# Reordering the delta stage: z products ahead of the turning, decay rows ahead of the next iteration

**Profiler page.** The page is one execution under the profiler, slowest core; times in us unless marked ns, Lnnn a source line. Parts: engine busy times, 40 slices in busy tenths (PEclk is TensorE's granted clock), DMA queues, the critical chain, the costliest instruction groups (busy, mean ns, idle before and its releaser), DMA issues.

```text
span 1039.1 us, 14423 instructions
## 1 busy us (share of the span) xinstructions
PE 969.8 (93%) x5405; PEld 805.6 (78%) x5405; DVE 590.2 (57%) x989; ACT 524.4 (50%) x912; POOL 23.2 (2%) x47
## 2 busy tenths in 40 slices
PE   5999998888889989999999899979999899999998
PEld 5989877777777867888888679966667688888876
DVE  5757864555555565555544667245663555555455
ACT  6644655555556346444444475134663644444453
POOL 5000000000000000000000000000000000000000
PEclk9999999999999999999999999977999899999999
DMA  9940221111111547777555554230002365655553
GB/s 315 301 158 2 87 76 41 41 42 41 41 42 61 185 137 227 222 243 228 172 193 175 183 170 155 82 122 1 1 1 81 122 180 184 197 169 180 182 163 121
DMA packets 105753, 138.27 MB, mean 133 GB/s; under 512 B 4569, under 2 KB 76514, under 8 KB 105698
## 3 DMA queue, kind: packets, MB, share of 16 engines
q1 hardware_dynamic: 103200, 130.04, 39.1%
q0 software_dynamic: 2160, 7.36, 2.1%
q10 hardware_dynamic: 338, 0.12, 0.0%
HBM read 136.45 MB, written 1.05 MB: 132 GB/s over the span
## 4 chain that ended last, share of the span: by engine, by line
PE 77%; ACT 9%; DVE 9%; issue 3%; DMA 1%; ACTq 0%; SPq 0%; DVEq 0%
PE ps L483 15%; PE ps L485 15%; PE ps L484 15%; PE ps L462 4%; PE ps L467 4%; DVE w_lo L1477 4%; PE ps L469 4%; PE ps L468 4%; ACT w_hi L1046 3%; PE ps L694 2%; PE ps L955 2%; PE ps L712 2%; PE ps L995 2%; PE ps L919 1%; PE ps L951 1%
## 5 line engine op out<-in xcount | busy, mean ns | idle before, releaser
L1477 DVE TENSOR_TENSOR w_lo<-w_raw,w_hi 128x2048 fp32r<-128x2048 f32 (+2 forms) x107 | 236.7, 2212 | 214.5 <-ACT w_hi L1046 214.4
L1046 ACT ACTIVATE w_hi<-w_raw 128x2048 fp32r<-128x2048 f32 (+2 forms) x107 | 197.8, 1848 | 216.4 <-PE ps L485 158.8
L483 PE MATMUL ps<-w_hi,x_hi 128*128 128x512 f32 x480 | 194.9, 406 | 13.7 <-DVE x_lo L1498 5.0
L485 PE MATMUL ps<-w_hi,x_lo 128*128 128x512 f32 x480 | 189.0, 394 | 0.0
L484 PE MATMUL ps<-w_lo,x_hi 128*128 128x512 f32 x480 | 188.4, 392 | 0.0
L483 PEld LDWEIGHTS ps<-w_hi,x_hi 128*128 128x128 f32 x480 | 91.0, 190 | 36.4 <-DVE w_lo L1477 9.4
L485 PEld LDWEIGHTS ps<-w_hi,x_lo 128*128 128x128 f32 x480 | 90.8, 189 | 19.8
L484 PEld LDWEIGHTS ps<-w_lo,x_hi 128*128 128x128 f32 x480 | 91.2, 190 | 16.9
L467 PE MATMUL ps<-x_hi,w_hi 128*128 128x256 f32 x320 | 91.7, 287 | 0.6 <-DVE w_lo L1511 0.6
L468 PE MATMUL ps<-x_lo,w_hi 128*128 128x256 f32 x320 | 90.5, 283 | 0.0
L469 PE MATMUL ps<-x_hi,w_lo 128*128 128x256 f32 x320 | 90.5, 283 | 0.0
(11 more groups left out here) (310 smaller groups left out, 1534.4 us busy)
## 6 DMA issues: line engine op xcount, KB each, us to landing
w_raw<-in_ffn_w_in SPq DMA_DIRECT2D x88, 512.0 KB, 4.6
w_raw<-in_ffn_w_out SPq DMA_DIRECT2D x40, 512.0 KB, 3.9
w_raw<-in_gdn_w_in SPq DMA_DIRECT2D x28, 512.0 KB, 4.8
gdn<-in_gdn_w_in SPq DMA_DIRECT2D x20, 512.0 KB, 8.8
w_raw<-in_gdn_w_out SPq DMA_DIRECT2D x16, 512.0 KB, 4.4
w_raw<-in_ple_w_gate SPq DMA_DIRECT2D x16, 512.0 KB, 4.6
w_raw<-in_kv_w SPq DMA_DIRECT2D x12, 512.0 KB, 4.4
qkvT<-in_cmp_w POOLq DMA_DIRECT2D x8, 512.0 KB, 5.3
```

The costliest lines, as they stand in the source:

```text
L483: mm(o, hi, w_h, start=first and kk == 0, stop=False, skip_group_check=True)
L485: return mm(o, lo, w_h, start=False, stop=end and kk == n - 1, skip_group_check=True)
L1046: A(whi[:, q, 0:n], ring_raw(u) if stage == "qkv" else raw[:, q, 0:n], ACT.Copy).then_inc(S["hi_done"], 1)
L1477: V.tensor_tensor(wlo[:, q, 0:n], ring_raw(u) if stage == "qkv" else raw[:, q, 0:n], whi[:, q, 0:n], ALU.subtract).then_inc(S["lo_done"], 1)
```

**Starting point.**

| what | value |
|---|---|
| median of 3 runs | 1037.79 us (1036.33 to 1038.69) |
| profiled execution, own time | 1040.99 us |
| span of its profile | 1039.1 us |
| granted TensorE clock, mean | 0.983 |
| PE busy | 969.8 us (93%) |
| DVE busy | 590.2 us (57%) |
| ACT busy | 524.4 us (50%) |
| 150 to 300 us: PE busy in each 50 us | 43.50, 43.88, 43.33 us |

**Task.**

```python
proj = h @ w_in                       # q, k, v (convolved, SiLU), z, beta, a
a_mat = where(strict, (kb @ k.T) * decay, 0) + eye
sol = triangular_solve(a_mat, concat([v * beta, kb * exp(gcum)]))   # unit lower triangular
qk = (q @ k.T) * decay
def step(state, ...):                 # over the chunks
    v_new = u - w @ state
    o = q_dec @ state + qk @ v_new
    state = state * exp(g_last) + k_dec.T @ v_new
o = rms_norm(o, o_norm) * silu(z)
mix = o @ w_out
```

**Change tried.** In the levels, `z_part(v - 1)` goes ahead of `turned(v, 0)`, and part 6 goes ahead of the last `z_products`. The decay rows of the next iteration are computed in the tail of this one, and their exponentials with them. The keys of the next iteration wait for less, the scaled values are taken from the bank before its copy, and the outputs' two products are split around the decay rows. The quarters of z's weights go one to a level, the output's square root from level 4 to level 1, and the output's squares and copies behind the SiLU of z.

```diff
--- before.py
+++ after.py
@@ -641,2 +641,11 @@
 
+            def decay_rows(j, c):
+
+                pe.wait_ge(S["gtri_done"], 2 * j + c + 1)
+                if c == 0 and j >= 2:
+                    pe.wait_ge(S["olo_done"], 2 * j - 2)
+                for n in range(4):
+                    last = mm(bank((0, 4)[c], 4, P)[:, n, :], gtri[:, c, n, :], tri_gt[:, :], start=True, stop=True)
+                last.then_inc(S["dA_ps"], 1)
+
             def delta(j):
@@ -644,7 +653,7 @@
                 def keys(c):
-                    pe.wait_ge(S["silu_done"], 10 + 2 * j if j < 2 else 16)
+                    if j < 2 and c == 0:
+                        pe.wait_ge(S["silu_done"], 10 if j == 0 else 16)
                     if j == 0:
                         pe.wait_ge(S["conv_done"], 15)
-                    else:
-                        pe.wait_ge(S["vn_sb"], 2 * j)
+                    elif c == 1:
                         pe.wait_ge(S["o_sb"], 2 * j)
@@ -656,11 +665,5 @@
 
-                def decay_rows(c):
-                    pe.wait_ge(S["gtri_done"], 2 * j + c + 1)
-                    if c == 1 and j >= 2:
-                        pe.wait_ge(S["olo_done"], 2 * j - 2)
-                    for n in range(4):
-                        last = mm(bank((4, 0)[c], 4, P)[:, n, :], gtri[:, c, n, :], tri_gt[:, :], start=True, stop=True)
-                    last.then_inc(S["dA_ps"], 1)
-
                 def decay_cols(c):
+                    if c == 1 and j:
+                        pe.wait_ge(S["o_sb"], 2 * j - 1)
                     o = bank((5, 1)[c], 4, P)
@@ -681,2 +684,3 @@
                     if v == 0:
+                        pe.wait_ge(S["dA_ex"], 2 * j + 2)
                         pe.wait_ge(S["a_sb"], 2 * j + c + 1)
@@ -717,3 +721,5 @@
                     q, kk = divmod(part, 4)
-                    if kk == 0:
+                    if kk < 3:
+                        pe.wait_ge(S["zq_lo"], 3 * (2 * j + q) + kk + 1)
+                    else:
                         pe.wait_ge(S["lo_done"], U0["z"] + 2 * j + q + 1)
@@ -726,10 +732,9 @@
 
+                if j == 0:
+                    decay_rows(0, 0)
+                    decay_rows(0, 1)
                 keys(0)
-                decay_rows(0)
-                keys(1)
-                decay_rows(1)
-                if j >= 2:
-                    pe.wait_ge(S["olo_done"], 2 * j - 3)
                 decay_cols(0)
                 decay_cols(1)
+                keys(1)
                 y_products(0, 0)
@@ -749,4 +754,4 @@
                     z_products(v - 1, 1)
-                    turned(v, 0)
                     z_part(v - 1)
+                    turned(v, 0)
                     z_products(v, 0)
@@ -754,2 +759,3 @@
                     turned(v, 1)
+                z_part(6)
                 z_products(LV - 1, 1)
@@ -766,6 +772,4 @@
                 last.then_inc(S["s_ps"], 1)
-                for n in range(4):
-                    last = mm(bank(1, 4, P)[:, n, :], dQ[:, 0, n, :], vn[:, 0, n, :], start=True, stop=True)
-                last.then_inc(S["o_ps"], 1)
-                z_part(6)
+                z_part(7)
+                pe.wait_ge(S["vn_sb"], 2 * j + 1)
                 pe.wait_ge(S["s_sb"], j + 1)
@@ -774,3 +778,7 @@
                 last.then_inc(S["ks_ps"], 1)
-                z_part(7)
+                for n in range(4):
+                    last = mm(bank(1, 4, P)[:, n, :], dQ[:, 0, n, :], vn[:, 0, n, :], start=True, stop=True)
+                last.then_inc(S["o_ps"], 1)
+                if j < 3:
+                    decay_rows(j + 1, 0)
                 pe.wait_ge(S["r1_sb"], j + 1)
@@ -780,7 +788,11 @@
                 last.then_inc(S["u_ps"], 1)
-                pe.wait_ge(S["vn_sb"], 2 * j + 2)
                 pe.wait_ge(S["qdec_sb"], j + 1)
                 for n in range(4):
-                    mm(bank(3, 4, P)[:, n, :], eq[:, n, :], Ss[:, n, :], start=True, stop=False)
-                    last = mm(bank(3, 4, P)[:, n, :], dQ[:, 1, n, :], vn[:, 1, n, :], start=False, stop=True)
+                    mm(bank(3, 4, P)[:, n, :], eq[:, n, :], Ss[:, n, :], start=n == 0, stop=False, skip_group_check=True)
+                if j < 3:
+                    decay_rows(j + 1, 1)
+                pe.wait_ge(S["vn_sb"], 2 * j + 2)
+                for n in range(4):
+                    last = mm(bank(3, 4, P)[:, n, :], dQ[:, 1, n, :], vn[:, 1, n, :], start=False, stop=n == 3,
+                              skip_group_check=True)
                 last.then_inc(S["o_ps"], 1)
@@ -1164,4 +1176,17 @@
             A(sm[6], balog[:, :, 0:HV], ACT.Exp, scale=-1.0).then_inc(S["ba_act"], 1)
+            def quarter(u, part):
+                q = u % 2
+                if part == 0:
+                    act.wait_ge(landed[q], 16 * (u - q) + 16 + 16 * q - RING_OFF)
+                    act.wait_ge(S["unit_done"], u - 1)
+                c4 = slice(part * 512, (part + 1) * 512)
+                A(whi[:, q, c4], raw[:, q, c4], ACT.Copy).then_inc(S["hi_done" if part == 3 else "zq_hi"], 1)
+
+            def z_quarter(m):
+                if m < 32:
+                    quarter(U0["z"] + m // 4, m % 4)
+
             taps(14)
-            split("z", 0)
+            z_quarter(0)
+            z_quarter(1)
             taps(15)
@@ -1173,10 +1198,2 @@
 
-                def quarter(u, part):
-                    q = u % 2
-                    if part == 0:
-                        act.wait_ge(landed[q], 16 * (u - q) + 16 + 16 * q - RING_OFF)
-                        act.wait_ge(S["unit_done"], u - 1)
-                    c4 = slice(part * 512, (part + 1) * 512)
-                    A(whi[:, q, c4], raw[:, q, c4], ACT.Copy).then_inc(S["hi_done" if part == 3 else "zq_hi"], 1)
-
                 def turned(v, c):
@@ -1203,5 +1220,5 @@
                     A(even(W[:, c], 1), even(over(ident[:, :], 1, 4), 1), ACT.Copy).then_inc(S["w_init"], 1)
-                for c in range(2):
-                    act.wait_ge(S["dA_ps"], 2 * j + c + 1)
-                    A(dA[:, c], bank((4, 0)[c], 4, P), ACT.Exp).then_inc(S["dA_ex"], 1)
+                if j == 0:
+                    decay_a(0, 0)
+                    decay_a(0, 1)
                 for c in range(2):
@@ -1219,13 +1236,8 @@
                         a_packed(v + 1)
+                    z_quarter(8 * j + v + 1)
                     w_packed(v, 1)
-                    turned(v, 1)
                     if v == 1 and j:
-                        o_squares(1, j - 1)
-                    if v <= 3:
-                        quarter(U0["z"] + 2 * j + 1, v - 1)
-                    if v == 3:
-                        quarter(U0["z"] + 2 * j + 1, 3)
-                    if v == 4 and j:
                         act.wait_ge(S["on_dve"], j)
                         A(ost[:, 1], ost[:, 1], ACT.Sqrt).then_inc(S["on_root"], 1)
+                    turned(v, 1)
                 if j:
@@ -1234,6 +1246,2 @@
                 A(Ss, bank(2, 4, P), ACT.Copy).then_inc(S["s_sb"], 1)
-                for part in range(4):
-                    quarter(U0["z"] + 2 * j + 2, part)
-                o_out(0, j)
-                o_squares(0, j)
                 if j == 0:
@@ -1246,7 +1254,22 @@
                     A(zs[:, a], bank(6 + a, 4, P), ACT.Silu).then_inc(S["zs_sb"], 1)
-                o_out(1, j)
                 if j < 3:
                     table(ACT.Exp)
+                o_out(0, j)
+                z_quarter(8 * j + 8)
+                if j < 3:
+                    decay_a(j + 1, 0)
+                z_quarter(8 * j + 9)
+                o_squares(0, j)
+                if j < 3:
+                    decay_a(j + 1, 1)
                 else:
-                    o_squares(1, 3)
+                    for part in range(4):
+                        quarter(U0["gout"], part)
+                o_out(1, j)
+                o_squares(1, j)
+
+            def decay_a(j, c):
+
+                act.wait_ge(S["dA_ps"], 2 * j + c + 1)
+                A(dA[:, c], bank((0, 4)[c], 4, P), ACT.Exp).then_inc(S["dA_ex"], 1)
 
@@ -1626,3 +1649,17 @@
             conv(15)
-            split("z", 0)
+
+            def quarter(u, part):
+                q = u % 2
+                if part == 3:
+                    dve.wait_ge(S["hi_done"], u + 1)
+                else:
+                    dve.wait_ge(S["zq_hi"], 3 * (u - U0["z"]) + part + 1)
+                c4 = slice(part * 512, (part + 1) * 512)
+                V.tensor_tensor(wlo[:, q, c4], raw[:, q, c4], whi[:, q, c4],
+                                ALU.subtract).then_inc(S["lo_done" if part == 3 else "zq_lo"], 1)
+
+            def z_quarter(m):
+                if m < 32:
+                    quarter(U0["z"] + m // 4, m % 4)
+            z_quarter(0)
             dve.wait_ge(S["cum_act"], 2)
@@ -1664,16 +1701,5 @@
 
-                def quarter(u, part):
-                    q = u % 2
-                    if part == 3:
-                        dve.wait_ge(S["hi_done"], u + 1)
```

(62 more changed lines are left out.)

**Forecast.** It took TensorE's own work to nearly fill the levels before the change, a TensorE-ScalarE chain to set them after, and ScalarE to bound the tail. Sum: 1037.8 + 22 - 12 = about 1047 us, range 1032 to 1056.

**Effect.** Change in run time: +1.0%.

The changed kernel takes 1049.24 us (median of 4 runs, 1047.19 to 1051.36), beside 1038.24 us for the kernel before: ratio 1.0105, 95% interval 1.0076 to 1.0134, so 11.0 us or 1.05% slower. The difference is small but clear of the noise. The profiled execution has a span of 1047.1 us.

The account below looks back on a forecast made before the run.

Parts of the forecast that it names:

- A level becomes one chain through TensorE and ScalarE: Delta-stage levels: z ahead of the first turning leaves its copy uncovered; ScalarE takes 1.95 us before the second turning.
- A level takes 5.25 us, the levels grow by 22 us: Six levels: 5.25 us each against about 4.7; with the square root, about 5.5 us an iteration, 22 in all.
- The square root in level 1 lengthens that level: Level 1: the moved square root counts within the levels' growth of about 5.5 us an iteration, without its own size.
- Boundaries give back 3 us each, the last tail 2, the entry 1: Tail and next beginning: 3 us saved at three boundaries, 2 in the last tail, 1 at the entry.
- The 12 us: Total saving claimed for the three boundaries, the last tail and the entry of the delta stage.
- The entry gains 1 us: Entry to the delta stage: 1 us saved, part of the 12 us.
- The strongest way to the other side, 1024 us: TensorE-bound tail saves 6 us a boundary, packing waits save 9.1, levels grow 4 each: 1024 us; faster given 0.17.

**Why the prediction was right, and which terms were off.**

The main cause: six products of z (1.4 us of TensorE work that uses no result of the level) moved ahead of the first half's turning. Behind it they run while ScalarE does its copy and the work that follows; ahead of it they only delay that round trip. With only that put back in the six levels, the changed kernel takes 1020.6 us instead of 1049.2. So this placement costs 28.6 us, and everything else in the change together gains 1039.05 - 1020.62 = 18.4 us; which of its parts gains how much was not tried one by one.

*A level becomes one chain through TensorE and ScalarE.* Right. The chain after the change is turning, copy, Ap, weight quarter, second packing, second turning, copy, products, z products. With the quarter alone taken out of the middle, a level fell from 5.11 to 4.77 us and the kernel to 1039.1 us, though the largest wait in the list hardly changed (16.3 to 15.7 us).

How much the same move costs depends on what it disturbs. In the changed kernel it lengthened a level from 3.96 to 5.11 us, 29.7 us over the stage: 7.4 for the quarter in the chain, 22.3 for the rest. In the kernel before, the same move alone lengthened the levels by 7.7 us and the kernel by 8.6. A level with z ahead and no quarter in the chain took about 4.8 us in both kernels; but in the kernel before the levels had averaged 4.9 us already (from the second iteration on), because ScalarE's squares, quarters and square root stood ahead of the next packing, and z ahead of the turning covered these.

*A level takes 5.25 us, the levels grow by 22 us.* The mechanism was right, the sizes were off. A level takes 5.11 us, and the levels grew by 19.4 us (26.9 to 33.0 in the first iteration, 29.3 to 33.8 in the others). The sum added whole durations of ScalarE's instructions, 0.38 + 0.62 + 0.55 and the packing's 0.4 = 1.95 us. In the trace they start before the one ahead has ended, here in the timeline of the kernel after (start, length, engine, line):

```profile
202.78 0.38 ACT L1201 ACTIVATE gdn<-ps 128x256 f32<-128x256 f32 x1 [2.16 <-PE ps L462]
203.06 0.62 ACT L1214 ACTIVATE scr<-gdn 128x512 f32<-128x512 f32 x1
203.58 0.62 ACT L1183 ACTIVATE w_hi<-w_raw 128x512 fp32r<-128x512 f32 x1
204.10 0.40 ACT L1206 ACTIVATE scr<-gdn 128x256 f32<-128x256 f32 x1
```

Start to start is 0.28, 0.52 and 0.52 us, and only the last one counts at its full 0.40 us: 1.72 us. The page "Perfetto Trace Analysis" of the Trainium skill, section "Optimizing Scalar/DVE Operations", says that the write acknowledgement of an instruction overlaps with the next one. The trace agrees that they overlap: 0.62 us long, but 0.52 us apart. The steps to the first copy were smaller too (0.26 us where 0.4 was taken), while the products measured 0.68 us and not 0.45, so that the chain as a whole is only 0.14 us short of the estimate.

The step from a level to the 22 us does not add up in the prediction: 5.25 against 4.7 in six levels is 3.3 us an iteration, where 5.5 was said, which leaves 2.2 us to the square root. It measured 0.8 to 0.9 us. The prediction does not mention part 6 of z, 1.4 us an iteration, which the change takes out of the tail into the end of the levels. Without it the levels grew by 13.8 us, 4.7 in the first iteration and 3.0 to 3.1 in the others.

*The square root in level 1 lengthens that level.* Right in direction: the step from the first half's turning in level 1 to that in level 2 takes 6.00 us (191.26 to 197.26) in the second iteration, against 5.1 in the other levels and 5.21 in the first iteration, which has no square root there. With z put back behind the turning the same step takes 4.74 us with the square root and 4.76 without it, both with a wait for the scaled values in them: the square root is covered.

*Boundaries give back 3 us each, the last tail 2, the entry 1.* The 12 us measured 9.5, and 5.6 us of that is part 6, which only changed places. The boundaries, from the tail to the next level 1, took 2.4, 3.8 and 3.7 us less, 9.9 where 9 was said; without part 6 they gave back 5.7. The reason given, that ScalarE's table loads and squares still bound them, fits the first boundary alone, whose chain of waits runs from the table load at 175.03 through copies, quarters and squares to 183. For the other two this step failed: TensorE works from the last products of the levels to 239.4 without a wait in its chain. Over the second boundary, first before, then after (us, busy and count of PE, PEld, DVE, ACT and POOL, clock, DMA share, GB/s):

```profile
212.26:235.13 22.87, 20.22 (x143) 17.14 (x141) 12.66 (x28) 15.19 (x33) 0.00 (x0) 1.00 0.16 48
221.66:240.75 19.09, 18.60 (x136) 16.03 (x135) 11.46 (x28) 14.73 (x39) 0.00 (x0) 1.00 0.18 57
```

TensorE idled 2.65 us there before and 0.49 now, so there was little more to gain. The last tail took only 0.9 us less: ScalarE's quarters of the output weights had been moved behind its squares, so VectorE finished the low part at 338.89 (336.39 plus 2.50), and the first product of the projection, at 338.99, waited 1.67 us behind TensorE's last work, against 0.40 us in the kernel before.

*The entry gains 1 us.* Wrong in sign: level 1 of the first iteration starts 1.3 us later (134.46 against 133.19). There the decay rows now go ahead of the keys and wait for a triangle from VectorE, 1.64 us idle where 1.13 had been, and their sixteen products then took 3.67 us at the lower clock. At the full clock sixteen such products take 1.8 us later in the same kernel (0.89 for eight). So the clock cost about 1.9 us here, and by this estimate the entry would have gained some 0.6 us without it.

*The strongest way to the other side, 1024 us.* One of its conditions came: the tail was bound by TensorE in two boundaries of three, but that was worth 3.8 us each, about 2.4 of it without part 6, and not 6. The waits for the packing, 9.1 us, did go, and with z put back their worth shows: the levels then take 26.1 us an iteration, 10.3 us less in all than in the kernel before, although they hold part 6 as well. With z ahead of the turning a longer chain took more than that back, and the levels grew by nearly 5 us an iteration.

The terms add up: 1.3 + 19.4 - 9.9 - 0.9 = 9.9 us at the end of the stage in the traces, where the prediction had 22 - 12 = 10. That this agrees so closely is luck: the levels were 2.6 us too high and what is given back 2.5 us too high. The medians are 11.0 us apart and the two profiled spans only 8.0: behind the stage the kernel before took 710.0 us at a mean clock of 0.97, the kernel after 708.1 at 0.98. So the stage's own marks, not the spans, give its size.

**What to carry to other kernels.**

Independent work belongs behind the instruction whose result makes a round trip to another engine, not ahead of it: the test is which chain gets shorter, not which wait in the list is longest. That a wait disappears does not show that a move paid: here 8 us of waits for the packing went away with z ahead of the turning, and with z behind it as well, and a level took 5.11 us in the one order and 3.96 in the other. Before such a move, write down the round trip of one period, from start to start, and see whether the filler runs beside it or in series with it. Before reading a table by stages, ask which work has crossed a border between them. And judge a bundle of reorderings piece by piece: 18 us of gain hid behind one line in the wrong place.

**What the runs showed of the hardware.**

At the entry to the stage, in the profiled execution of the changed kernel, the granted clock was lower over just the decay rows; in the kernel before it was not. Windows of the kernel after (us, busy and count of PE, PEld, DVE, ACT and POOL, clock, DMA share, GB/s):

```profile
120.60:122.60 2.00, 0.40 (x5) 0.29 (x3) 2.00 (x6) 1.66 (x6) 0.00 (x0) 1.00 0.00 0
122.60:126.30 3.70, 3.66 (x18) 3.66 (x19) 3.63 (x9) 0.60 (x1) 0.00 (x0) 0.54 0.00 0
```

and of the kernel before:

```profile
120.60:122.10 1.50, 0.39 (x5) 0.29 (x4) 1.50 (x5) 1.43 (x6) 0.00 (x0) 1.00 0.00 0
122.10:126.00 3.90, 3.87 (x34) 3.86 (x35) 3.90 (x9) 0.85 (x3) 0.00 (x0) 1.00 0.02 4
```

After 1.64 us of idling the clock was 0.54 over the sixteen products of the decay rows, so mostly the lower of its two levels, 1.2 GHz, and they took 3.67 us; after 1.13 us of idling in the kernel before it stayed at 1.00, or 2.4 GHz. Two other kernels enter the stage in the same way as the changed one, and the clock fell there too: with only the z products put back it was 0.67 from 122.6 to 126.3 us, and with the weight quarter moved behind the copy 0.64, each time lasting into the keys. In all three, level 1 starts 13.85 us after the small product that ends the work ahead of the stage (120.61 in the changed kernel), against 12.58 us in the kernel before. The kernel before with only z moved ahead, which enters as the kernel before does, kept the clock at 1.00. "TensorE: Matmul & The Clock Gate" of the Trainium skill, section "Part 1: The HAM clock gate", describes a gate with a full and a half rate that follows recent activity; both levels show here. That the longer idling caused the fall was not tried by itself, nor was the entry with keys ahead of the decay rows.
